# Two weight pairs of the next expert split before the loop turns, sigmoid read-out first, and two activation tables requested earlier

**Profile.** One profiled execution on the slowest core, in us unless ns is written; L12 is line 12 of the kernel. 1 busy time (PEld: TensorE's weight loads), 2 busy tenths in 40 slices (PEclk: granted clock), 3 DMA queues, 4 the chain that ended last, 5 costly groups with the idle time before them and its releaser, 6 DMA issues.

```text
span 1563.9 us, 21029 instructions
## 1 busy us (share of the span) xinstructions
PE 1489.4 (95%) x6895; PEld 1021.2 (65%) x6895; DVE 1234.1 (79%) x1144; ACT 1002.6 (64%) x806; POOL 374.5 (24%) x306
## 2 busy tenths in 40 slices
PE   6989999995899999999999999999999999999995
PEld 5866654354566766666667666666666676766663
DVE  4333554235799999999999999999999999999985
ACT  4233444232577777777777777777777777777763
POOL 3002222000232222222233322222223332222221
PEclk9989999996899999999999999999999999999996
DMA  8200102407799999999999999999999999999954
GB/s 294 95 14 2 54 0 108 187 36 260 260 358 374 361 387 375 363 374 375 358 383 369 349 380 362 386 362 376 365 376 359 379 373 350 385 358 396 362 181 142
DMA packets 92841, 454.70 MB, mean 291 GB/s; under 512 B 11342, under 2 KB 11712, under 8 KB 60048
## 3 DMA queue, kind: packets, MB, share of 16 engines
q1 hardware_dynamic: 84288, 432.34, 72.3%
q0 software_dynamic: 8528, 22.04, 6.4%
HBM read 438.93 MB, written 20.12 MB: 294 GB/s over the span
## 4 chain that ended last, share of the span: by engine, by line
PE 79%; DVE 2%; ACT 1%; DMA 1%; issue 0%; POOL 0%; DVEq 0%; ACTq 0%; POOLq 0%
PE bank L671 69%; PE bank L634 4%; PE bank L665 3%; PE bank L686 1%; PE bank L623 0%; PE bank L538 0%; DMA sum_rows<-misc,row_idx 0%; PE bank L659 0%; PE bank L564 0%; DVE ring L1374 0%; PE bank L613 0%; PE bank L583 0%; DVE res L1368 0%; DMA ring<-sum_rows 0%; PE bank L569 0%
## 5 line engine op out<-in xcount | busy, mean ns | idle before, releaser
L671 PE MATMUL bank<-parts 128*96 128x512 f32 x3072 | 995.2, 398 | 5.2 <-DVE low L1151 3.1
L1151 DVE TENSOR_TENSOR low<-ring,parts 128x2048 fp32r<-128x2048 f32 x384 | 870.3, 2287 | 73.5 <-ACT parts L870 73.5
L870 ACT ACTIVATE parts<-ring 128x2048 fp32r<-128x2048 f32 x384 | 738.3, 1924 | 275.4 <-PE bank L671 275.2
L671 PEld LDWEIGHTS bank<-parts 128*96 128x96 f32 x3072 | 499.5, 163 | 227.4 <-issue 15.1
L671 PE MATMUL bank<-low,parts 128*96 128x512 f32 x1536 | 609.7, 397 | 0.0
L671 PEld LDWEIGHTS bank<-low,parts 128*96 128x96 f32 x1536 | 249.7, 163 | 99.6
L1472 POOL DMA_INDIRECT misc<-ffn_rows,tok_idx x32 | 79.8, 2492 | 649.9 <-DVE tok_idx L1241 649.9
L527 PE MATMUL bank<-parts 128*128 128x512 f32 (+4 forms) x888 | 155.4, 336 | 5.5 <-DVE parts L998 2.8
L527 PEld LDWEIGHTS bank<-parts 128*128 128x128 f32 (+1 forms) x888 | 132.8, 197 | 31.1 <-issue 7.4
L1495 POOL DMA_INDIRECT gate_rows_sb<-gate_rows,gate_idx x32 | 88.0, 2750 | 25.0 <-POOL gate_idx L1492 25.0
L998 DVE TENSOR_TENSOR parts<-ring,parts 128x512 fp32r<-128x512 f32 x40 | 29.5, 737 | 71.2 <-ACT parts L774 71.2
(11 more groups left out here) (200 smaller groups left out, 869.9 us busy)
## 6 DMA issues: line engine op xcount, KB each, us to landing
ring<-in_w_gu_dram SPq DMA_DIRECT2D x256, 1024.0 KB, 7.5
ring<-in_w_down_dram SPq DMA_DIRECT2D x128, 1024.0 KB, 7.1
ring<-in_w_in_dram SPq DMA_DIRECT2D x6, 2048.0 KB, 8.8
ring<-in_w_out_dram SPq DMA_DIRECT2D x1, 4096.0 KB, 12.8
res<-in_x_dram SPq DMA_DIRECT2D x4, 512.0 KB, 5.5
sum_rows<-misc SPq DMA_DIRECT2D x4, 512.0 KB, 11.8
ffn_rows<-ring SPq DMA_DIRECT2D x4, 512.0 KB, 2.8
ring<-sum_rows SPq DMA_DIRECT2D x4, 512.0 KB, 5.0
```

The source lines that it names most:

```text
L671: mm = pe.matmul(out_bank[0:SLOTS, :], lhs[:, x_half, k, :], w[:, q * 512:(q + 1) * 512], start=(start and n == 0), stop=(stop and n == 2))
L870: act.activation(stage[:, g % STAGES, :, :], src, ACT.Copy).then_inc(hi_done, step_of(it, g))
L1151: v.tensor_tensor(dst, src, stage[:, g % STAGES, :, :].bitcast(F32), ALU.subtract).then_inc(lo_done, step_of(it, g))
```

**Timings so far.**

| what | before |
|---|---|
| median of 3 runs | 1564.96 us |
| profiled execution, its own time | 1565.68 us |
| span of that execution in the trace | 1563.9 us |
| PE busy | 1489.4 us (95%) |
| DVE busy | 1234.1 us (79%) |
| ACT busy | 1002.6 us (64%) |
| share of PE in the chain that ended last | 79% |
| granted TensorE clock, mean | 0.977 |
| granted clock at 380 to 402 us, 402 to 417 us, 417 to 450 us | 0.95, 0.66, 1.00 |
| lower part of the turned rows on DVE (L1299), mean of one | 951 ns |

**Computes.**

```
def clamped_swiglu(gu):
    gate, lin = jnp.split(gu, 2, axis=-1)
    gate = jnp.minimum(gate, 7.0)
    lin = jnp.clip(lin, -7.0, 7.0)
    return (lin + 1.0) * (gate * jax.nn.sigmoid(1.702 * gate))

def expert_block(xb, e):                       # one block of rows of one expert
    hid = clamped_swiglu(xb @ w_gu[e] + b_gu[e])   # 1024 -> 2 x 1024
    return hid @ w_down[e] + b_down[e]             # 1024 -> 1024

# y = sum over the 4 experts of a token, weighted by its gates
return rms_norm(h + y, g_final)[:, 16:]
```

**Change tried.** The loops of ACT and DVE are turned by two pairs: pairs 0 and 1 of an item are split at the end of the pass before (or ahead of the loop, for its first pass), and a pass begins with pair 2. At a turn ACT does the sigmoid ahead of the upper part of `xsT`, and DVE the product with the gate banks ahead of the lower part of `xsT`. Two activations of one element are added, whose results nobody reads: a sigmoid after the first `xsT` and a square root after the last `ys`. PE, POOL and SyncE are as they were.

```diff
@@ -373,6 +373,7 @@
 
             return (P * b, P) if b >= 0 else (0, META)
 
+        AHEAD = 2
         EARLY_UPPER = ((0,), (1, 2), (3,), ())
         EARLY_LOWER = ((), (0,), (1,), (2, 3))
         masks_before = [sum(1 for h, b in att_items[:i] if b >= 0) for i in range(NI + 1)]
@@ -897,12 +898,15 @@
 
                 act.activation(dst[:, 0, :, :].rearrange("p (a b) c -> p a (b c)", b=4), turn_banks, ACT.Copy).then_inc(done, 1)
 
-            def read_gate_and_up(n, used):
+            def read_gate(n, used):
 
                 act.wait_ge(pair_used, used)
                 if not isinstance(n, int):
                     act.wait_ge(hid_ready, n)
                 act.activation(sig_t, gate_banks, ACT.Sigmoid, scale=ALPHA).then_inc(sig_done, 1)
+
+            def read_up():
+
                 act.activation(lin_t, up_banks, ACT.Copy, bias=1.0).then_inc(up_read, 1)
 
             def outputs_out(it):
@@ -914,16 +918,19 @@
 
             act.wait_ge(xs_turned, 1)
             upper_turned(xsT, xsT_hi)
+            act.activation(rs[:, NT + 1:NT + 2], eps_t[:, :], ACT.Sigmoid)
             for g in range(STAGES, GU_PAIRS):
                 upper(None, g)
             act.wait_ge(table_ready, 2)
             trip = act.value_load(trips[0:1, 0:1], min_val=E - 1, max_val=E - 1 + EXTRA)
+            for g in range(AHEAD):
+                upper(0, g)
+            read_gate(0, through(None, GU_PAIRS - 1))
             act.wait_ge(xs_turned, 2)
-            act.wait_ge(pair_used, through(None, GU_PAIRS - 1))
             upper_turned(xsT, xsT_hi)
-            read_gate_and_up(0, through(None, GU_PAIRS - 1))
+            read_up()
             with act.Fori(0, trip) as it:
-                for g in range(PAIRS):
+                for g in range(AHEAD, PAIRS):
                     upper(it, g)
                     if g == 3:
                         outputs_out(it)
@@ -931,13 +938,16 @@
                         act.wait_ge(hid_turned, it + 1)
                         act.wait_ge(pair_used, it * PAIRS + PAIRS)
                         upper_turned(hidT, hidT_hi)
+                read_gate(it + 1, through(it, GU_PAIRS - 1))
                 act.wait_ge(xs_turned, it + 3)
-                act.wait_ge(pair_used, through(it, GU_PAIRS - 1))
                 upper_turned(xsT, xsT_hi)
-                read_gate_and_up(it + 1, through(it, GU_PAIRS - 1))
-            for g in range(GU_PAIRS, PAIRS):
-                upper(trip, g, GU_PAIRS)
-                if g == GU_PAIRS:
+                read_up()
+                for g in range(AHEAD):
+                    upper(it + 1, g)
+            for g in range(GU_PAIRS + AHEAD - 1, PAIRS):
+                if g >= GU_PAIRS + AHEAD:
+                    upper(trip, g, GU_PAIRS)
+                if g == GU_PAIRS + AHEAD - 1:
                     act.wait_ge(hid_turned, trip + 1)
                     act.wait_ge(pair_used, trip * PAIRS + PAIRS)
                     upper_turned(hidT, hidT_hi)
@@ -947,6 +957,7 @@
             act.wait_ge(slot_gate_ready, trip + 2)
             act.activation(ys, down_banks, ACT.Copy, scale=slot_gate[:, 0:1]).then_inc(ys_ready, 1)
 
+            act.activation(rs[:, NT:NT + 1], eps_t[:, :], ACT.Sqrt)
             for i in range(NT):
                 act.wait_ge(final_sum, i + 1)
                 if i >= 1:
@@ -1298,10 +1309,13 @@
                 upper_part, lower_part = (dst[:, i, :, :].rearrange("p (a b) c -> p a (b c)", b=4) for i in range(2))
                 v.tensor_tensor(lower_part, turn_banks, upper_part.bitcast(F32), ALU.subtract).then_inc(done, 1)
 
-            def glu(n):
+            def gate_product(n):
 
                 v.wait_ge(sig_done, n + 1)
                 v.scalar_tensor_tensor(out=sig_t, in0=sig_t, scalar=SIG_TOP, in1=gate_banks, op0=ALU.min, op1=ALU.mult).then_inc(gate_read, 1)
+
+            def glu(n):
+
                 v.wait_ge(up_read, n + 1)
                 v.tensor_scalar(lin_t, lin_t, LIMIT + 1.0, 1.0 - LIMIT, ALU.min, ALU.max).then_inc(up_cut, 1)
                 v.wait_ge(gate_read, n + 1)
@@ -1327,11 +1341,14 @@
                     v.tensor_copy(gates_T, banks[6][0:E, :].rearrange("p (a b) -> p a b", b=P)).then_inc(dense_ready, 1)
             prepare(2)
             v.wait_ge(table_ready, 2)
+            for g in range(AHEAD):
+                lower(0, g)
+            gate_product(0)
             lower_turned(xsT, xsT_hi, 1, xsT_lo)
             glu(0)
             trip = v.value_load(trips[0:1, 0:1], min_val=E - 1, max_val=E - 1 + EXTRA)
             with v.Fori(0, trip) as it:
-                for g in range(PAIRS):
+                for g in range(AHEAD, PAIRS):
                     lower(it, g)
                     if g == 4:
                         v.wait_ge(y_out, it * 16 + 16)
@@ -1345,15 +1362,17 @@
                         match_slots(it + 3)
                     if g == 8:
                         lower_turned(hidT, hidT_hi, it, hidT_lo)
+                gate_product(it + 1)
                 lower_turned(xsT, xsT_hi, it + 2, xsT_lo)
                 glu(it + 1)
-
-            lower(trip, GU_PAIRS, GU_PAIRS)
+                for g in range(AHEAD):
+                    lower(it + 1, g)
+
             lower_turned(hidT, hidT_hi, trip, hidT_lo)
             v.wait_ge(y_out, trip * 16 + 16)
             v.wait_ge(idx_step, trip * 3 + 3)
             v.tensor_copy(row_idx[:, :], row_tab[:, bass.ds(trip, 1)]).then_inc(row_moved, 1)
-            for g in range(GU_PAIRS + 1, PAIRS):
+            for g in range(GU_PAIRS + AHEAD, PAIRS):
                 lower(trip, g, GU_PAIRS)
             v.wait_ge(y_out, trip * 16 + 32)
             v.tensor_copy(row_idx[:, :], row_tab[:, bass.ds(trip + 1, 1)]).then_inc(row_moved, 1)
```

**Forecast.** PE was taken to bound the passes, leaving gains only at two places that occur once: 5.4 us at the first turn and 1.28 us at the last norm. In all 1564.96 - 6.7 = 1558.3 us, range 1556.0 to 1561.0.

**After the run.** The kernel now needs 0.51% less time.

| | before | after |
|---|---|---|
| median of the runs side by side | 1563.82 us (5 runs, 1561.34 to 1565.74) | 1556.15 us (5 runs, 1552.14 to 1557.40) |
| ratio, 95% interval | | 0.9949 [0.9937, 0.9960] |
| profiled execution, time and span | 1565.68 us, 1563.9 us | 1552.14 us, 1550.3 us |

The ratio makes 0.0051 x 1563.82 = 8.0 us less. Beside the 6.7 us that were forecast this is more, though the forecast ratio of 0.9957 lies within the interval. (The ratio compares runs side by side and can differ a little from the quotient of the two medians.)

A forecast was written before the change was run, and what follows sets the result against it.

The forecast's parts named there:

- the passes of the loop gain nothing: Passes of the loop: PE sets the time, idle only 5.2 us over 3072 products, so turning ACT's and DVE's loops gains nothing.
- PE starts pair 0 of the second item 4.9 us earlier: First turn: pair 0 of the next item begins at 407.1 us instead of 412.00 us, 4.9 us earlier.
- the sigmoid's table is there when it is needed: First turn: with the change the sigmoid's table load of 1.28 us no longer stands between pair 7 and pair 0.
- The shorter gap may give some 0.5 us of this back: First turn: pair 0 ran 5.05 us at a low clock, against 2.78 each earlier; the shorter gap returns some 0.5 us.
- The last item keeps its wait: Last item: its wait stays, as its outputs are read after the same transposes; no gain was counted there.
- the square root's load is worth 1.28 us: Last norm: the square root's table load, 1.28 us on the chain, moves to ACT's idle time during the last scatter.
- The absolute range: Whole kernel: the time after the change, predicted at 1558.3 us, lies between 1556.0 and 1561.0 us.

**Why the prediction fell short.**

The main cause of the measured gain is that the first two pairs (0 and 1; a pair is 1 MB of an expert's weights, and 12 make an item) of the second item are split while PE still works on the first item. With the two pairs ahead, the early tables and the old order at the turn, PE took 8.80 us from the end of pair 7, the last gate and up pair of the first item, to the end of pair 0 of the second, against 13.41 us with the early tables alone; the new order alone made it 12.60 us. The kernel before needed 14.43 us, the whole change 7.15 us in one execution and 8.69 us in another. With the pairs ahead and the old order the kernel took 1555.74 us, ratio 0.9945, no slower than the whole change with 0.9949.

The forecast of 6.7 us less had this cause right. What failed is the size of two terms: what TensorE's clock gives back behind the shorter gap, put at 0.5 us, and what the last item gains, put at nothing.

- **That the passes of the loop gain nothing** held. From the end of the first pair 0 to the end of the last transposes the kernel took 1105.90 us before and 1105.91 us after, and the same within 0.2 us in every variant. PE sets the time there.
- **That PE starts pair 0 of the second item 4.9 us earlier** held: the gap between the end of pair 7 and the start of pair 0 shrank from 9.38 to 4.21 us in one execution and to 4.63 us in another, so by 5.2 and 4.8 us.
- **That the sigmoid's table is there when it is needed** held, but with the turned loops the early request isn't needed for it. Without both early requests, but with the loops turned and the sigmoid first, the load ran in ACT's idle time 3.5 us ahead of the sigmoid, and the gap was 4.69 us all the same. With the old loops and the old order the early request did shorten the gap, from 9.38 to 7.98 us. The Trainium skill, "ScalarE: Activation LUTs", section "What ACT_TABLE_LOAD costs", puts a switch at about 1.28 us for the load and another 1.38 us of drain. The trace agrees with the first figure only: in the kernel before, ACT ended its last copy at 404.12 us, loaded from 404.14 for 1.28 us, and started the sigmoid at 405.43, with no further 1.38 us.
- **"The shorter gap may give some 0.5 us of this back"** is the step that was mis-sized. Pair 0 took 5.05 us before; after the change 4.06 us in one execution and 2.94 in another, so the clock gave back 1.0 to 2.1 us. Filling the old gap with products that nobody reads left its length at 9.39 us and cut pair 0 to 3.01 us, at a granted clock of 1.00 instead of 0.66: by that one profile the slow products came from PE's idle time.
- **"The last item keeps its wait"** was true of the wait (2.15 us before and after; what is read out there are the outputs of the item before the last, not the last item's own) and missed what follows it, a term put at nothing. The 48 down products of the last item took 12.96 us before, and 11.43 or 12.77 us after. The second down pair of that item is now split before the wait ends. With the gap at the first turn filled and the loops not turned, the clock stayed full here, PE waited 0.92 us for that pair's lower part, and the 48 products took 12.56 us. So the turned loops are worth about 1.1 us there where the clock stays up (12.56 to 11.43), and 0.2 us where it falls (12.96 to 12.77), each by single executions. Whether turned loops also make it likelier that the clock stays up there is not shown.
- **That the square root's load is worth 1.28 us** held within the noise: it left the chain of the last norm, and the stretch behind the last item's products shrank from 25.85 to 24.67 us with the two early tables alone. That kernel took 1562.17 us against 1563.91, ratio 0.9989; without the early tables, but with the loops turned, the ratio was 0.9958 against 0.9949 of the whole change.

The sum by stretches is thus 14.43 - 8.69 = 5.7 us at the first turn, 0.2 us in the last item and about 1 us behind it, 6.9 us together, where the clock falls at both places; and 7.3 + 1.5 + 1.4 = 10.2 us where it stays up at both. Two further profiles with two pairs ahead lost the clock at the first turn and kept it in the last item; for the changed kernel that case would make 5.7 + 1.5 + 1.1 = 8.3 us by the same rows. The measured 8.0 us (0.9949 [0.9937, 0.9960]) lie between the ends; how often each case occurs isn't settled by the profiles at hand. The absolute range had a second fault: it stood on a median of 1564.96 us from three runs, and the 25 runs that were taken beside most experiments have 1563.91 us.

**What to carry to other kernels.**

A software pipeline that is full in its passes can still be empty at its first and last turn. Turning the loops of ACT and DVE, which prepare PE's work, by two pairs cost nothing in the passes here (1105.90 and 1105.91 us) and shortened both ends, where PE stood idle. Price a wait of TensorE together with the products behind it, and give that term a range from "clock lost" to "clock kept": here one and the same pair took 4.06 us in one execution and 2.94 in another. Before adding an early request for an activation table, try a reordering: here the load ran at 398.67 us, while the activation that needs it waited for other work until 402.22 us. At the last norm, where nothing was reordered, the early request did take the load off the chain.

**What the runs showed of the hardware.**

The granted clock behind one and the same gap of PE differs between executions of one kernel. In the last item, after 2.15 us without work, it was 1.00 (2.4 GHz) over the next 3.6 us in one execution and 0.67 over the next 4.6 us in another. At the first turn, 3.5 us after the end of pair 7 and with nothing but the transposes in between, the biases took 0.70 us in one execution and 1.11 us in the other.

The end of the first item's pair 7 falls between 396.46 and 402.69 us in eight profiles, a spread of 6.2 us, although PE's program up to there is the same in all of them; in two executions of the changed kernel it came at 399.18 and 402.69 us. Single executions of one kernel therefore differ by more than the 1.28 us of a table load.
